# Local attention softmax: the mask added in PSUM by TensorE, the scaling on VectorE, copies ahead of the next exponential

**Trace summary.** The page is one execution under the profiler, slowest core; times in us unless marked ns, Lnnn a source line. Parts: engine busy times, 40 slices in busy tenths (PEclk is TensorE's granted clock), DMA queues, the critical chain, the costliest instruction groups (busy, mean ns, idle before and its releaser), DMA issues.

```text
span 2733.9 us, 32899 instructions
## 1 busy us (share of the span) xinstructions
PE 2504.0 (92%) x12514; PEld 1971.3 (72%) x12514; DVE 1209.1 (44%) x1765; ACT 876.5 (32%) x1283; POOL 111.7 (4%) x186
## 2 busy tenths in 40 slices
PE   5899999999899887899999989999989828899997
PEld 2477788899778434778877778778878527788886
DVE  4523233565553676543222353323355385533334
ACT  1422222444431456343222242222244302422222
POOL 1011000000000110000011000100000000000000
PEclk9999999999999899889999989999979969799999
DMA  7566322455312000132356312552212113132322
GB/s 289 196 219 226 128 96 75 151 176 183 130 62 83 31 1 1 62 108 85 100 200 224 130 58 93 193 181 94 91 55 93 70 46 107 49 102 81 108 77 77
DMA packets 91167, 309.53 MB, mean 113 GB/s; under 512 B 10960, under 2 KB 11632, under 8 KB 89776
## 3 DMA queue, kind: packets, MB, share of 16 engines
q1 hardware_dynamic: 67824, 221.75, 24.2%
q0 software_dynamic: 21936, 84.88, 8.7%
q10 hardware_dynamic: 1296, 1.38, 0.1%
HBM read 299.58 MB, written 8.39 MB: 113 GB/s over the span
## 4 chain that ended last, share of the span: by engine, by line
PE 81%; DVE 8%; ACT 4%; DMA 2%; issue 2%; POOLq 0%; POOL 0%; DVEq 0%; ACTq 0%
PE psum L451 24%; PE psum L452 23%; PE psum L453 23%; PE psum L582 2%; DMA mod_raw<-in_w_mod 2%; PE psum L460 2%; PE psum L873 1%; DVE spectrum L359 1%; DVE term L352 1%; PE psum L740 1%; PE psum L604 1%; DVE w_lo L1297 1%; PE psum L862 1%; DVE stats L1767 1%; ACT w_hi L893 0%
## 5 line engine op out<-in xcount | busy, mean ns | idle before, releaser
L451 PE MATMUL psum<-h_hi,w_hi 128*128 128x512 f32 (+1 forms) x2256 | 860.4, 381 | 28.4 <-DVE h_lo L1480 13.7
L452 PE MATMUL psum<-h_lo,w_hi 128*128 128x512 f32 (+1 forms) x2256 | 848.4, 376 | 0.0
L453 PE MATMUL psum<-h_hi,w_lo 128*128 128x512 f32 (+1 forms) x2256 | 847.5, 376 | 0.0
L451 PEld LDWEIGHTS psum<-h_hi,w_hi 128*128 128x128 f32 x2256 | 429.3, 190 | 128.1 <-issue 35.1
L1297 DVE TENSOR_TENSOR w_lo<-raw,w_hi 128x1024 fp32r<-128x1024 f32 (+2 forms) x442 | 470.6, 1100 | 65.3 <-ACT w_hi L893 61.4
L893 ACT ACTIVATE w_hi<-raw 128x1024 fp32r<-128x1024 f32 (+2 forms) x442 | 405.8, 951 | 251.2 <-PE psum L453 243.7
L453 PEld LDWEIGHTS psum<-h_hi,w_lo 128*128 128x128 f32 x2256 | 429.1, 190 | 77.2
L452 PEld LDWEIGHTS psum<-h_lo,w_hi 128*128 128x128 f32 x2256 | 429.8, 191 | 74.0 <-issue 1.0
L451 PE MATMUL psum<-act_hi,w_hi 128*128 128x512 f32 (+1 forms) x880 | 331.5, 377 | 7.5 <-DVE w_lo L1297 5.5
L453 PE MATMUL psum<-act_hi,w_lo 128*128 128x512 f32 (+1 forms) x880 | 329.2, 374 | 0.0
L452 PE MATMUL psum<-act_lo,w_hi 128*128 128x512 f32 (+1 forms) x880 | 329.1, 374 | 0.0
(11 more groups left out here) (229 smaller groups left out, 1812.5 us busy)
## 6 DMA issues: line engine op xcount, KB each, us to landing
raw<-in_gate_up SPq DMA_DIRECT2D x220, 512.0 KB, 4.2
mod_raw<-in_w_mod POOLq DMA_DIRECT2D x144, 512.0 KB, 5.6
raw<-in_down_a SPq DMA_DIRECT2D x80, 384.0 KB, 3.5
raw<-in_down_b SPq DMA_DIRECT2D x80, 320.0 KB, 3.0
raw<-in_hy_in SPq DMA_DIRECT2D x24, 512.0 KB, 3.5
raw<-in_mix_in SPq DMA_DIRECT2D x22, 512.0 KB, 3.5
filt_dram<-made SPq DMA_DIRECT2D x6, 1024.0 KB, 3.8
filt<-filt_dram POOLq DMA_DIRECT2D x2, 3072.0 KB, 10.9
```

The costliest lines, as they stand in the source:

```text
L451: pe.matmul(out, w_hi[:, slot, c:c + P], hi, start=start, stop=False)
L452: pe.matmul(out, w_hi[:, slot, c:c + P], lo, start=False, stop=False)
L453: return pe.matmul(out, w_lo[:, slot, c:c + P], hi, start=False, stop=stop)
```

**Starting point.**

- time, median of 3 runs: 2737.83 us (2731.96 to 2738.38)
- profiled execution: time, span: 2735.59 us, 2733.9 us
- busy in the whole span: PE, DVE, ACT: 2504.0 (92%), 1209.1 (44%), 876.5 (32%) us
- busy from 916 to 1096 us: PE, DVE, ACT: 139.67, 125.22, 107.89 us of 180
- granted clock from 916 to 1096 us: 0.92
- first and last masking instruction of a unit (L1765): 916.9 and 1091.5 us

**Reference program.**

```python
def window_attention(q, k, v, kc, vc, sink):
    ...
    valid = (jnp.abs(kj - T - qi) <= WINDOW)[None] & (kpos >= 0) & (kpos < L)
    scale = HEAD_DIM ** -0.5
    s_loc = jnp.einsum('bnqgrd,bnkgd->bngrqk', qb, kb).astype(F32) * scale
    s_loc = jnp.where(valid[None, :, None, None], s_loc, NEG)
    s_ctx = jnp.einsum('bnqgrd,bcgd->bngrqc', qb, kc).astype(F32) * scale
    ...
    p = jax.nn.softmax(jnp.concatenate([s_loc, s_ctx, s_sink], -1), axis=-1).astype(v.dtype)
    o = (jnp.einsum('bngrqk,bnkgd->bnqgrd', p[..., :3 * T], vb)
         + jnp.einsum('bngrqc,bcgd->bnqgrd', p[..., 3 * T:-1], vc))
```

**Change tried.** The mask is added to the scores in PSUM by matmuls with the identity as weights: one for an edge block, two for an inner one. The own keys' scores are put at the end of their bank, so that they and the context scores make one contiguous row, `score_row`. VectorE takes the maximum from PSUM directly; ScalarE's exponential reads PSUM and applies the scale, with the negative maximum (against a negated sink that is made once) as its bias. The weights are normalized by VectorE instead of ScalarE. VectorE does take(`s`) before normalize(`s-1`), and ScalarE does copy_out(`s-1`) before exps(`s`).

```diff
+        neg_sink = sb("neg_sink", [P, HEADS])
...
+        def score_row(u):
+
+            i, w = u % 2, window(u)[4]
+            both = psum[:, 2 * i:2 * i + 2, :].rearrange("p b c -> p (b c)")
+            return both[:, SEQ + CTX - w:SEQ + CTX]
...
+                pe.wait_ge(side_loaded, 32)
...
                     a = 2 * (u % 2)
-                    pe.matmul(psum[:, a, 0:(hi - lo) * P], q, k[:, lo * P:hi * P], start=True, stop=True)
+                    own = psum[:, a, SEQ - (hi - lo) * P:SEQ]
+                    pe.matmul(own, q, k[:, lo * P:hi * P], start=True, stop=False)
+                    if lo < n:
+                        pe.matmul(own[:, 0:P], ident[:, :], mask[:, 0:P], start=False, stop=hi == n + 1)
+                    if hi > n + 1:
+                        pe.matmul(own[:, (hi - lo - 1) * P:(hi - lo) * P], ident[:, :], mask[:, 2 * P:3 * P], start=False, stop=True)
                     pe.matmul(psum[:, a + 1, 0:CTX], q, k[:, SEQ:ALL], start=True, stop=True).then_inc(scores_ready, 1)
...
                 def exps(u):
                     w, i = window(u)[4], u % 2
                     act.wait_ge(scores_read, u + 1)
-                    act.activation(probs[:, i, 0:w], probs[:, i, 0:w], ACT.Exp, bias=stats[:, i, 1:2],
+                    if u >= 2:
+                        act.wait_ge(probs_turned, u - 1)
+                    act.activation(probs[:, i, 0:w], score_row(u), ACT.Exp, bias=stats[:, i, 1:2], scale=QK_SCALE,
                                    accum_out=stats[:, i, 2:3])
...
-                def normalize(u):
-                    w, i = window(u)[4], u % 2
-                    act.wait_ge(rsum_ready, u + 1)
-                    act.activation(probs[:, i, 0:w], probs[:, i, 0:w], ACT.Copy, scale=stats[:, i, 5:6]).then_inc(probs_ready, 1)
...
                     if 1 <= s <= UNITS:
-                        normalize(s - 1)
+                        copy_out(s - 1)
                     if s < UNITS:
                         exps(s)
-                    if 1 <= s <= UNITS:
-                        copy_out(s - 1)
...
                 def take(u):
-                    h, n, lo, hi, w = window(u)
-                    own, m, i = w - CTX, (lo - n + 1) * P, u % 2
+                    h, i = window(u)[0], u % 2
                     dve.wait_ge(scores_ready, u + 1)
-                    if u >= 2:
-                        dve.wait_ge(probs_turned, u - 1)
-                    dve.scalar_tensor_tensor(probs[:, i, 0:own], psum[:, 2 * i, 0:own], QK_SCALE, mask[:, m:m + own], ALU.mult, ALU.add)
-                    seq(dve.tensor_scalar(probs[:, i, own:w], psum[:, 2 * i + 1, 0:CTX], QK_SCALE, None, ALU.mult))
-                    seq(dve.tensor_reduce(stats[:, i, 0:1], probs[:, i, 0:w], AX.X, ALU.max))
-
-                    dve.tensor_scalar(stats[:, i, 1:2], stats[:, i, 0:1], sink[:, h:h + 1], -1.0, ALU.max,
-                                      ALU.mult).then_inc(scores_read, 1)
+                    seq(dve.tensor_reduce(stats[:, i, 0:1], score_row(u), AX.X, ALU.max))
+
+                    dve.tensor_scalar(stats[:, i, 1:2], stats[:, i, 0:1], -QK_SCALE, neg_sink[:, h:h + 1], ALU.mult,
+                                      ALU.min).then_inc(scores_read, 1)

                 def normalize(u):
                     w, i = window(u)[4], u % 2
                     dve.wait_ge(exp_ready, u + 1)
                     seq(dve.tensor_tensor(stats[:, i, 4:5], stats[:, i, 2:3], stats[:, i, 3:4], ALU.add))
-                    dve.reciprocal(stats[:, i, 5:6], stats[:, i, 4:5]).then_inc(rsum_ready, 1)
+                    seq(dve.reciprocal(stats[:, i, 5:6], stats[:, i, 4:5]))
+                    dve.tensor_scalar(probs[:, i, 0:w], probs[:, i, 0:w], stats[:, i, 5:6], None, ALU.mult).then_inc(probs_ready, 1)
...
                 dve.wait_ge(gate_ready, 2)
+                seq(dve.tensor_scalar(neg_sink[:, :], sink[:, :], -1.0, None, ALU.mult))
...
-                    if 1 <= s <= UNITS:
-                        normalize(s - 1)
                     if s < UNITS:
                         take(s)
+                    if 1 <= s <= UNITS:
+                        normalize(s - 1)
```

More of the change, by code:

```diff
@@ L316, in build @@
         ret_scores, att_ready, ret_done = sem("ret_scores"), sem("att_ready"), sem("ret_done")
-        table_ready, rsum_ready = sem("table_ready"), sem("rsum_ready")
+        table_ready = sem("table_ready")
         weighed = [square[:, 0, :], square[:, 1, :], sumsq[:, :], idle_hi[:, G_W:G_W + SEQ]]
@@ L1830, in attention_retention @@
                         att_out((s - 10) // 8)
+                    if s < UNITS:
+                        take(s)
                     if 1 <= s <= UNITS:
                         normalize(s - 1)
-                    if s < UNITS:
-                        take(s)
                     if s - INVERTED - 3 in PAIR_END:
```

**Predicted.** The prediction took the attention stage to be bound by two about equally long parallel things, a loop over units and TensorE's own work. -40 + 13 + 39 = +12 us, less 5, gave +7: 2745 us, range 2729 to 2759.

**Outcome.** Change in run time: +0.74%.

| | before | after |
|---|---|---|
| time, median | 2735.37 us (2731.96 to 2738.38, 4 runs) | 2755.07 us (2754.76 to 2757.54, 4 runs) |
| ratio to before | | 1.0074, 95% interval 1.0057 to 1.0092 |
| profiled span | 2733.9 us | 2753.1 us |
| first score matmul to first matmul of the output projection | 914.36 to 1098.70 us, 184.34 us | 914.36 to 1114.82 us, 200.46 us |
| PE busy in that stretch, and not busy | 143.32, 41.02 us | 156.59, 43.87 us |

The change made the kernel 0.74% slower. Of the 19.2 us by which the span grew, 16.1 lie in the attention stage. There VectorE and ScalarE have 7.5 and 23.3 us less to do, and TensorE has 13.3 us more to do and is idle for 2.9 us more.

The account below looks back on a forecast made before the run.

Parts of the forecast that it names:

- slower: Whole kernel: the case that the change lengthens its time, forecast at +7 us; chance 0.40.
- same: Whole kernel: the case that the change leaves its time about as it was; chance 0.37.
- ScalarE's passes no longer hold TensorE back: Attention stage: TensorE's waits for ScalarE, 18.8 us ahead of scores and 21.4 us ahead of transposes, mostly vanish; -40 us.
- 48 mask matmuls: Attention stage, TensorE: added mask work of two passes each at 0.14 us, 13 us in all.
- A new serial piece: Attention stage: transposes of unit s-1 wait for scores and maximum of unit s, then scaling; 68 us over 32 units.
- It leaves TensorE idle for 39 us: Attention stage: only retention scores, 29.4 us, fill TensorE's 68 us wait for VectorE, leaving 39 us idle.
- 5 off for faster instructions: Attention stage, VectorE: 5 us off, as scaling may outrun the maximum and part of 7.8 us was queueing.
- Sum: Attention stage: -40 + 13 + 39 = +12 us, less 5 us, so +7 us.

**Why the prediction had the sign and the mechanism right and the size too small.**

The main cause of the loss is one line's place: VectorE takes the maximum of unit `s` before it normalizes unit `s-1`. With that order alone put back, and all else of the change kept, the kernel took 2722.72 us against 2755.07: the order costs 32 us. The rest of the change, with VectorE's order of before, gains 10 us (2722.72 against 2732.82 of the kernel before, measured beside it). In the unchanged kernel the same swap alone cost 46 us.

The prediction was 2745 us, +7, in a range of 2729 to 2759; measured was 2755.07, +19.7. It had given "slower" a chance of 0.40, hardly more than "same" with 0.37. Its steps:

- *ScalarE's passes no longer hold TensorE back, so most of some 40 us of waits vanish.* Right for the kernel as a whole, where 3.1 us of them were left, but more than the removed passes alone give. The wait of the scores for ScalarE's copies fell from 18.7 to 3.1 us, and the transposes no longer wait for ScalarE directly. The fall alone does not show this, as in the kernel before, with only VectorE's order swapped and ScalarE's work unchanged, the wait for the copies fell to 3.7 us too: TensorE stood still ahead of the transposes instead, for 64.3 us. What prices it is the whole change with VectorE's order put back: 3.2 us of waits for the copies and 17.9 us ahead of the transposes, now for VectorE. So the change without VectorE's new order takes away 40.1 - 21.1 = 19 us of these waits. With ScalarE's order put back instead (exponential first) the kernel took 2751.69 us, no clear difference, and the wait for the copies was 5.4 us. So the copies' place does little to relieve TensorE in the kernel after; with VectorE's order of before no run separates the two.
- *48 mask matmuls add 13 us of TensorE work.* Right: TensorE's busy time in the stage grew from 143.32 to 156.59 us, by 13.3, at the same mean granted clock of 0.91. Without the mask matmuls the kernel took 2744.04 us, so they cost 9 to 11 us of the total, and the loss against before stays.
- *A new serial piece: scores, maximum, sum, reciprocal, scaling, transposes.* Right, and it is what decided. In a step of the trace after, VectorE's piece lasts from 989.84 to 991.77 us, with TensorE idle for about 1 us of it.
- *It leaves TensorE idle for 39 us (68 us of VectorE's instructions less 29.4 us of retention scores), and I take 5 off for faster instructions.* This step failed, though only in size: 39.6 us were idle ahead of the transposes, and not 34. VectorE's instructions were faster by just those 5 us: 24.2 + 6.8 + 6.7 + 5.2 + 20.0 = 62.9 us instead of 68. But TensorE waits for more than these instructions. By the timeline of the kernel after, 70.6 us lie between the end of the scores and the start of the transposes, over the 31 steps that have both. In most steps some 0.1 us of them are hand-overs, 0.04 us ahead of the maximum and 0.06 us behind the scaling; VectorE was late by up to 1.1 us where it was still at work on retention, and in the first of these steps it waited 2.3 us for ScalarE's exponentials. TensorE filled 32.2 of the 70.6 us, with the retention scores and, in four steps, with the sums for retention's root mean square. That leaves 38.4 us idle, and 1.2 more ahead of the last transposes. The seven steps in which no retention scores fill the gap hold 17.5 of the 38.4 us.
- *Sum.* In the stage: idle before the scores -15.6, idle before the transposes 39.6 - 21.4 = +18.2, busy +13.3, together +15.9 of the measured 16.1 us. Had the 5 us not been taken off, the forecast would have been +12; the waits for copies that were left make it +15. The runs price the parts otherwise. Without the new order the stage would have been 27 us shorter by these terms (-40 + 13), and it was 12.2 us shorter (172.14 us against 184.34); the order itself was to cost 34 us (39 - 5), and it cost 28.3 us there (200.46 against 172.14). Both terms were too large, by 14.8 and 5.7 us, with opposite signs, so that their errors cancel in part: that is luck. The other 3.1 us of the profiled span lie behind the stage, in code that is the same; no run isolates them.

The forecast let nothing but the retention scores fill the gap, and that was nearly right, because of what TensorE's own program puts behind the transposes: the product with the values (1.02 us in odd steps) and the retention values (1.01 us in a step with an item). Whatever delays the transposes delays those and the next scores. In one step of the kernel after, the retention values start at 992.59, right at the end of the transposes that had waited, although VectorE had weighed their inputs by 986.57. The Trainium skill, "TensorE: Matmul & The Clock Gate", section "Step-by-step: what each phase is for", says that matmuls stay in program order and that only weight loads are pulled ahead. The trace agrees with these times.

Three comparable steps (640 wide, one item, no product with the values) put it in small: 5.16 us before (the scores' start from 981.37 to 986.53), 5.52 after, 4.48 with VectorE's order put back. The difference of the last two is 1.04 us; the measured 32 us over 32 units are 1.0.

**What to carry to other kernels.**

When two engines work a software pipeline in lockstep, write down for each step which engine's program order forces an *older* item's second half behind a *newer* item's first half. Here the older unit's exponentials had been ready for nearly two microseconds, but its instructions stood behind a wait for the newer unit's scores, and so the transposes of 28 of 32 units waited for a full hand-over there and back. When a change bundles order and work, price them apart: this one had 10 us of gain hidden under 32 us of loss.

**What the runs showed of the hardware.**

VectorE's scaling within SBUF needed half as long for a further column as the maximum over the same float32 elements. The scaling takes 486 ns for 512 columns and 553 ns for 640 (67 / 128 = 0.52 ns for a further column); the maximum from PSUM takes 690 and 823 ns in the mean (133 / 128 = 1.04 ns). PSUM is not the reason: in the kernel before, the maximum read SBUF and took 686 and 820 ns. The Trainium skill, "VectorE: DVE Perf Modes", section "Mode 2×_2P — use both read ports for one tensor", tells of two results a cycle for a one-tensor operation that stays within SBUF, float32 included. The trace agrees, as the scaling passes two columns in the time in which the maximum passes one.

In four of its 32 places the scaling took 1.25 to 1.32 us instead of 0.49 to 0.55 (a fifth took 0.84), each of the four times while GpSimd added up decay tables, from two inputs in SBUF (L1964); no other scaling ran beside these additions. The timeline of the kernel after shows one of them (start, us, engine and line):

```profile
1001.48 2.93 POOL L1964 TENSOR_TENSOR decay_ctx<-spare_lo 128x512 f32<-128x512 f32 x2
...
1003.44 1.32 DVE L1780 TENSOR_SCALAR probs<-probs,stats 128x640 f32<-128x640 f32 x1
```

That is about 4 x 0.8 = 3 us in all, on a path that every transpose waits for. With VectorE's order put back, the scaling again took 1.25 to 1.32 us at just the four places that overlap these additions. The maximum from PSUM ran beside them in three steps at its usual 0.68 to 0.81 us. The Trainium skill, "GPSIMD Engine Reference", section "1. Specifications", calls GpSimd's SBUF interfaces shared with VectorE, with contention for VectorE's instructions in a 2-port mode or with two SBUF inputs. These four places agree with it; no run took GpSimd's work away to prove it.

With the changed order the matmuls were slower as well. TensorE was busy for 156.59 us in the stage of the kernel after, at a mean granted clock of 0.91 (a mix of its two levels, 1.2 and 2.4 GHz), and for 149.68 us at 0.93 with VectorE's order put back and the same matmuls: 6.9 of the 28.3 us by which the two stages differ are slower matmuls, 21.4 are idle time. With ScalarE's order put back, the same matmuls and 39.2 us of waits ahead of the transposes, it was 158.83 us at 0.87. These are single profiles, so that the longer waits brought the clock down is likely and not shown.
